# The first instructions reordered with products of ones, and a convolution that multiplies its outer taps ahead of the shift

### Which function is being tuned?

```python
for l in range(2):                                   # first block
    h = rmsnorm(x, attn_norm_g[l])                   # x * rstd * g
    proj = h @ w_in[l]
    ...                                              # two kinds of attention; latents: rmsnorm, then a product
    x = x + concatenate([ya, yb], axis=-1) @ w_out[l]

def conv3_centred(x, w):                             # along 64 neighbours, zero at both ends
    ...
    return w[0] * x_prev + w[1] * x + w[2] * x_next

# second block, even mixer, gate of width 1024
u = conv3_centred(a_c * a_x, conv_w)
y_a = a_b * u * silu(gate_a)
return concatenate([y_b, y_a], axis=-1) @ w_out
```

### What was edited?

- At the start ScalarE issues the loads in the order gcols, ident, ccols, takes a silu of one column of `ones` (which loads the table), and then turns and splits in that order; the silu of ccols comes behind four of each. The first load of X is cut in two of 256 columns each. The lists of SyncE, VectorE and TensorE follow this.
- TensorE multiplies `ones` by `ones` eight times before its first turn and three times between the first two (into AB0, whose content is not read). The twelve products of slot 0 are put in an order with those of `wl` last.
- Turns with a scale alone are scaled and rounded by one activation for each 128x256 half from the bank; VectorE takes the rest from the bank with `scalar_tensor_tensor`.
- The outer taps of the convolution are multiplied (`tap`) for both tiles ahead of the shift; TensorE adds both shifted products in one bank for each tile; VectorE adds the centre (`conv_sum`) and multiplies by `a_b` (`conv_out`).

```diff
@@
+WARM_FIRST, WARM_NEXT = 8, 3
@@ def turn_hi
-            if scale is not None:
+            if bias is not None:
...
+            elif scale is not None:
+                for j in range(n):
+                    ins = nc.scalar.activation(dst[:, j, :], bank[:, j, :], ACT.Copy, scale=scale[j])
+                ins.then_inc(xh_ready, 1)
+                return
@@ def turn_lo
+            if scale is not None:
+                for j in range(n):
+                    ins = nc.vector.scalar_tensor_tensor(out=lo[:, j, :], in0=src[:, j, :], scalar=scale[j],
+                                                         in1=hi[:, j, :].bitcast(F32), op0=ALU.mult, op1=ALU.subtract)
+                ins.then_inc(bank_free(m), 1)
+                return
@@ sync
-                    if l == 0 and p < 4:
-                        cs = slice(COLS * p, COLS * p + COLS)
-                        sp.dma_start(X[:, :, cs], x[:, :, cs]).then_inc(x_loaded[p], 16)
+                    if l == 0 and p == 0:
+                        sp.dma_start(X[:, :, 0:256], x[:, :, 0:256]).then_inc(once("x_first"), 16)
+                    if l == 0 and 1 <= p < 5:
+                        cs = slice(256 if p == 1 else COLS * (p - 1), COLS * p)
+                        sp.dma_start(X[:, :, cs], x[:, :, cs]).then_inc(x_loaded[p - 1], 16)
@@ scalar
-            first = [(gcols[:], A["gcols"]), (ccols[:], A["ccols"])]
+            act.dma_start(gcols[:], A["gcols"]).then_inc(once("gcols_loaded"), 16)
             act.dma_start(ident[:], A["ident"]).then_inc(ident_loaded, 16)
-            for dst, src in first:
-                act.dma_start(dst, src).then_inc(c_loaded, 16)
+            act.dma_start(ccols[:], A["ccols"]).then_inc(c_loaded, 16)
+            act.wait_ge(k_ready, 1)
+            nc.scalar.activation(st[:, 53:54], ones[:, 0:1], ACT.Silu)
...
                 if l == 0:
-                    act.wait_ge(c_loaded, 16 * len(first))
+                    act.wait_ge(once("gcols_loaded"), 16)
+                    for m in range(4):
+                        turn_x(l, m)
+                        hi()
+                    act.wait_ge(c_loaded, 16)
                     nc.scalar.activation(scols[:], ccols[:], ACT.Silu).then_inc(silu_c, 1)
-                    for m in range(4):
-                        hi()
-                        turn_x(l, m)
@@ vector
                 if l == 0:
                     for m in range(4):
+                        turn_x(l, m)
                         lo()
-                        turn_x(l, m)
...
-            c0, c1, c2 = (pa[:, 256 + 512 * k:768 + 512 * k] for k in range(3))
-
-            def conv(n):
-
-                t, c = n % 2, n // 2
+            centre = pa[:, 256:1280].rearrange("p (t n) -> p t n", t=TT)
+
+            def tap(c, k):
+
                 cs = slice(512 * c, 512 * c + 512)
                 dve.wait_ge(once("u_ready"), c + 1)
...
+                dst = a_x[:, :, cs] if k == 0 else Vf[:, :, cs] if k == 2 else centre
+                w = cw[k][:, cs].rearrange("p (t n) -> p t n", t=1).to_broadcast([P, TT, 512])
+                nc.vector.tensor_tensor(dst, a_c[:, :, cs], w, ALU.mult).then_inc(once("tapped"), 1)
+
+            def conv_sum(n):
+
+                t, c = n % 2, n // 2
+                dve.wait_ge(once("tapped"), 3 * c + 3)
                 dve.wait_ge(once("shifted"), n + 1)
-                nc.vector.tensor_tensor(c0, AB[0][:, :], cw[0][:, cs], ALU.mult)
-                nc.vector.tensor_tensor(c2, AB[1][:, :], cw[2][:, cs], ALU.mult).then_inc(once("shift_read"), 1)
-                dve.wait_ge(once("shift_read"), n + 1)
-                link(nc.vector.tensor_tensor(c1, a_c[:, t, cs], cw[1][:, cs], ALU.mult))
-                link(nc.vector.tensor_tensor(c1, c1, c0, ALU.add))
-                link(nc.vector.tensor_tensor(c1, c1, c2, ALU.add))
-                nc.vector.tensor_tensor(Y[:, t, 1024 + 512 * c:1536 + 512 * c], c1, a_b[:, t, cs], ALU.mult)\
-                    .then_inc(once("conv_done"), 1)
+                nc.vector.tensor_tensor(centre[:, t, :], AB[n % 2][:, :], centre[:, t, :], ALU.add).then_inc(once("shift_read"), 1)
+
+            def conv_out(c):
+
+                cs = slice(512 * c, 512 * c + 512)
+                dve.wait_ge(once("shift_read"), 2 * c + 2)
+                nc.vector.tensor_tensor(Y[:, :, 1024 + 512 * c:1536 + 512 * c], centre, a_b[:, :, cs], ALU.mult)\
+                    .then_inc(once("conv_done"), 2)
...
-                if n in (5, 7, 9, 11):
-                    conv((n - 5) // 2)
+                if n in (4, 5):
+                    tap(0, 2 if n == 4 else 1)
                 if n == 6:
                     times_x(1)
-                if n == 12:
+                if n in (7, 8, 11):
+                    tap(1, {7: 0, 8: 2, 11: 1}[n])
+                if n in (9, 12):
+                    conv_sum(2 * (n // 12))
+                    conv_sum(2 * (n // 12) + 1)
+                if n in (10, 14):
+                    conv_out(n // 14)
+                if n == 13:
                     gate_a(0)
@@ tensor
-            pe.wait_ge(ident_loaded, 16)
             pe.wait_ge(k_ready, 1)
+
+            def warm(n):
+
+                for _ in range(n):
+                    nc.tensor.matmul(AB[0][:, 0:P], ones[:], ones[:], start=True, stop=True)
...
+            warm(WARM_FIRST)
+            pe.wait_ge(ident_loaded, 16)
...
+                def first_slot():
+
+                    places = [(k, t) for k in range(KPB) for t in range(TT)]
+                    pe.wait_ge(psum_free, 1)
+                    pe.wait_ge(xh_ready, 1)
+                    pe.wait_ge(hi_ready, 1)
+                    for k, t in places:
+                        nc.tensor.matmul(L[0][:, t, :], xth[:, k, t * P:t * P + P], wh[:, 0, k, :], start=k == 0, stop=False,
+                                         skip_group_check=True)
+                    turned(pe, TURN["x", 0, 0])
...
+                    pe.wait_ge(lo_ready, 1)
...
+                    last.then_inc(split_free, 1)
...
-                for m in range(0 if l else 2):
-                    turn_x(l, m)
+                if l == 0:
+                    turn_x(l, 0)
+                    warm(WARM_NEXT)
+                    turn_x(l, 1)
                 for m in range(SLOTS):
                     if l and m < 4:
                         turn_x(l, m + 4)
-                    turned(pe, TURN["x", l, m])
-                    step(m)
+                    if l == 0 and m == 0:
+                        first_slot()
+                    else:
+                        turned(pe, TURN["x", l, m])
+                        step(m)
...
             for q in range(2 * SLOTS):
-                if q in (1, 3, 5, 7):
-                    n = (q - 1) // 2
-                    t, c = n % 2, n // 2
-                    if n:
-                        pe.wait_ge(once("shift_read"), n)
-                    pe.wait_ge(once("u_ready"), c + 1)
-                    for d in range(2):
-                        last = nc.tensor.matmul(AB[d][:, :], shifts[:, P * d:P * d + P], U[:, t, 512 * c:512 * c + 512],
-                                                start=True, stop=True)
-                    last.then_inc(once("shifted"), 1)
+                if q in (3, 7):
+                    c = q // 7
+                    pe.wait_ge(once("tapped"), 3 * c + 2)
+                    for t in range(TT):
+                        if c:
+                            pe.wait_ge(once("shift_read"), t + 1)
+                        for d, src in enumerate((ar(6144, TT, 1024), Vf)):
+                            last = nc.tensor.matmul(AB[t][:, :], shifts[:, P * d:P * d + P], src[:, t, 512 * c:512 * c + 512],
+                                                    start=d == 0, stop=d == 1)
+                        last.then_inc(once("shifted"), 1)
```

More of the change, by code:

```diff
@@ L453, in turn_hi, with turn_lo @@
             src = bank
-            if scale is not None:
+            if bias is not None:
                 T = Tb[(m - 1) % 2]
                 for j in range(n):
[L457 to L460, removed]
+                    ins = nc.scalar.activation(T[:, j, :], bank[:, j, :], ACT.Identity, scale=scale[j], bias=bias[j])
                 link(ins)
                 src = T
+            elif scale is not None:
[3 more added lines that the diff above has]
+                return
             nc.scalar.activation(dst, src[:, 0:n, :], ACT.Copy).then_inc(xh_ready, 1)
-        def turn_lo(dve, m, h, hi, lo, scaled):
+        def turn_lo(dve, m, h, hi, lo, scaled, scale=None):
             src, n = (Tb if scaled else TP)[(m - 1) % 2], hi.shape[1]
             dve.wait_ge(xh_ready, h)
+            if scale is not None:
[4 more added lines that the diff above has]
+                return
             nc.vector.tensor_tensor(lo, src[:, 0:n, :], hi.bitcast(F32), ALU.subtract).then_inc(bank_free(m), 1)
@@ L731, in attention_layer @@
                         else:
+                            act.wait_ge(once("x_first"), 16)
```

(54 more changed lines are left out.)

### What did one profiled run look like?

The page is one execution under the profiler, slowest core; times in us unless marked ns, Lnnn a source line. Parts: engine busy times, 40 slices in busy tenths (PEclk is TensorE's granted clock), DMA queues, the critical chain, the costliest instruction groups (busy, mean ns, idle before and its releaser), DMA issues.

```text
span 1730.7 us, 22292 instructions
## 1 busy us (share of the span) xinstructions
PE 1682.1 (97%) x8078; PEld 1390.5 (80%) x8078; DVE 1338.1 (77%) x1797; ACT 903.7 (52%) x1374; POOL 141.9 (8%) x202
## 2 busy tenths in 40 slices
PE   7999999999999999999999999999999999999996
PEld 6888888888888888888877878778767778878885
DVE  6978878879777879687966777778876978667766
ACT  7447564465466734555844456655533364444432
POOL 1100000001100000011211200000101101110000
PEclk9999999999999999999999999999999999999998
DMA  8956544658755545789977933334949869877653
GB/s 303 327 204 194 181 161 159 207 178 296 261 175 179 183 144 190 264 280 347 334 254 231 364 102 123 123 124 150 321 152 350 310 232 318 284 254 233 220 203 112
DMA packets 110194, 390.60 MB, mean 226 GB/s; under 512 B 16188, under 2 KB 16588, under 8 KB 108460
## 3 DMA queue, kind: packets, MB, share of 16 engines
q1 hardware_dynamic: 74672, 268.99, 44.1%
q0 software_dynamic: 27856, 101.19, 18.9%
q10 hardware_dynamic: 7566, 19.08, 3.1%
HBM read 385.02 MB, written 4.19 MB: 225 GB/s over the span
## 4 chain that ended last, share of the span: by engine, by line
PE 81%; DVE 9%; ACT 4%; issue 3%; DMA 2%; ACTq 0%; DVEq 0%; SPq 0%
PE L L339 22%; PE L L341 22%; PE L L340 22%; PE TP L443 3%; DVE wl L292 2%; ACT wh L271 1%; PE AB L1913 1%; PE AB L1840 1%; DMA stage<-in_w_stream 1%; DMA arena<-in_w_gate 1%; PE TP L1926 1%; PE AB L2213 1%; PE AB L2144 1%; DVE macc L606 1%; PE AB L1916 1%
## 5 line engine op out<-in xcount | busy, mean ns | idle before, releaser
L339 PE MATMUL L<-wh,xth 128*128 128x512 f32 (+1 forms) x1952 | 790.6, 405 | 10.4 <-DVE wl L292 4.0
L292 DVE TENSOR_TENSOR wl<-stage,wh 128x1024 fp32r<-128x1024 f32 x504 | 612.4, 1221 | 232.9 <-ACT wh L271 232.1
L271 ACT ACTIVATE wh<-stage 128x1024 fp32r<-128x1024 f32 x504 | 529.5, 1056 | 486.9 <-PE L L341 352.9
L341 PE MATMUL L<-wh,xtl 128*128 128x512 f32 (+1 forms) x1952 | 763.7, 391 | 0.0
L340 PE MATMUL L<-wl,xth 128*128 128x512 f32 (+1 forms) x1952 | 762.5, 391 | 0.0
L339 PEld LDWEIGHTS L<-wh,xth 128*128 128x128 f32 x1952 | 368.6, 189 | 88.6 <-DVE wl L292 7.8
L341 PEld LDWEIGHTS L<-wh,xtl 128*128 128x128 f32 x1952 | 368.5, 189 | 78.2
L340 PEld LDWEIGHTS L<-wl,xth 128*128 128x128 f32 x1952 | 369.2, 189 | 75.2 <-issue 4.5
L606 DVE SCALAR_TENSOR_TENSOR macc<-mstage,scols,macc 128x1024 f32<-128x1024 f32 x240 | 307.0, 1279 | 6.3 <-DMA mstage<-in_w_mod 5.5
L635 POOL DMA_DIRECT2D mstage<-in_w_mod x192 | 138.8, 723 | 1440.9 <-DVE macc L606 1003.6
L704 ACT ACTIVATE pa<-pa,st 128x128 f32<-128x128 f32 x96 | 43.0, 450 | 69.7 <-DVE st L1207 36.5
(11 more groups left out here) (222 smaller groups left out, 1326.0 us busy)
## 6 DMA issues: line engine op xcount, KB each, us to landing
stage<-in_w_stream SPq DMA_DIRECT2D x504, 512.0 KB, 4.5
mstage<-in_w_mod POOLq DMA_DIRECT2D x192, 512.0 KB, 6.2
X<-in_x SPq DMA_DIRECT2D x4, 512.0 KB, 7.8
arena<-in_ctx ACTq DMA_DIRECT2D x1, 2048.0 KB, 13.8
x_kept<-X ACTq DMA_DIRECT2D x1, 2048.0 KB, 11.1
X<-x_kept ACTq DMA_DIRECT2D x1, 2048.0 KB, 9.0
arena<-in_b_ada ACTq DMA_DIRECT2D x2, 1024.0 KB, 10.0
arena<-in_ln_g ACTq DMA_DIRECT2D x2, 1024.0 KB, 9.6
```

The source lines that it names most:

```text
L271: nc.scalar.activation(wh[:, s % SPLITS].rearrange("p a b -> p (a b)"), stage[:, s % RING, :], ACT.Copy).then_inc(hi_ready, 1)
L292: nc.vector.tensor_tensor(wl[:, s % SPLITS].rearrange("p a b -> p (a b)"), stage[:, s % RING, :], wh[:, s % SPLITS].rearrange("p a b -> p ...
L339: nc.tensor.matmul(o, xh, w[0], start=start, stop=False, skip_group_check=True)
L341: last = nc.tensor.matmul(o, xl, w[0], start=False, stop=True, skip_group_check=True)
```

### How long did it take before?

| | |
|---|---|
| median of three runs | 1738.06 us (1732.85, 1738.06, 1738.98) |
| the profiled execution's own time | 1732.64 us |
| its span | 1730.7 us |
| TensorE busy | 1682.1 us, 97% |
| VectorE busy | 1338.1 us, 77% |
| ScalarE busy | 903.7 us, 52% |
| chain that ended last | PE 81%, DVE 9%, ACT 4%, issue 3%, DMA 2% |
| DMA share, 11.04 to 25 us | 0.98 (357 GB/s) |
| DMA share, 1252 to 1284 us (the convolution) | 0.49 (159 GB/s) |

### What happened to the run time?

About level: a run takes 0.37% less time than it did.

| | before | changed |
|---|---|---|
| median of 20 runs each | 1733.45 us (1731.31 to 1739.81) | 1727.38 us (1723.18 to 1732.81) |
| ratio of the times, 95% interval | | 0.9963 [0.9956, 0.9971] |
| span of the profiled execution | 1730.7 us | 1725.7 us |
| TensorE busy | 1682.1 us | 1684.4 us |
| mean granted clock of TensorE | 0.991 | 0.990 |

The kernel is faster by 0.37%, 6.4 us of 1733.45, with 5.1 to 7.6 us as the interval (the two medians lie 6.1 us apart; the text goes by the ratio).

A forecast was written before the change was run, and what follows sets the result against it. The prediction took TensorE as the limit, busy 1682.1 of 1730.7 us. Its terms, 3.6 + 1.4 + 2.5 + 0.5 = 8.0 us off 1738.06, gave 1730.1, predicted as 1730.0 us, range 1724.5 to 1735.0.

The forecast's parts named there:

- The start: Start of the kernel: first product at about 7.4 us in place of 11.04, a gain of 3.6 us.
- That ScalarE's wait for ccols held the start: Start: ACT stood until 7.7 us for ccols, needed only by the silu; part of the start's 3.6 us.
- The clock: About 3.6 us from 11.04 at half rate cost 1.8 us; products of ones win 1.4 of it.
- Each slot has 2.7 us of TensorE work in front of the next: First slots: queues nearly full until 25 us, but each slot has 2.7 us of TensorE work before the next.
- The convolution: Shift banks: TensorE waits 2.9 us in all; two summed pairs replace four rounds, leaving 0.4, a gain of 2.5 us.
- the way to the other side: Earlier start takes the streams' slack, modulation sums hold VectorE and low halves, more waits come: 1742 us; slower 0.03.
- The turns: Turns of layer 1 and the latents drop an ACT pass; of 1.4 us of waits perhaps 0.5 goes.
- The sum: Whole kernel: 3.6 + 1.4 + 2.5 + 0.5 = 8.0 us, taken from 1738.06 us.

The follow-up runs named there:

- three other kernels with this start: The changed kernel with the convolution as before (0.9990), with the short reload of X (0.9950), and with the short squares (0.9966); ratios against the kernel before.

### Why was the prediction right in direction and range, and which of its terms missed?

**The cause.** TensorE bounds the kernel, and the change lets it begin its first product 2.9 us sooner, run slot 0 at the full clock, which brings 1.7 us more, and pass the convolution 3.07 us faster. About 2.4 us of this is given back at two places where the weights come too late. The changed kernel takes 0.9963 [0.9956, 0.9971] of the time, 6.4 us less. With the start alone it was 0.9990 [0.9978, 1.0001], with the convolution alone 0.9981 [0.9969, 0.9994]: 1.7 and 3.3 us, a sum that fits within the intervals. The convolution is the surer of the two, as its interval alone lies below 1; which is the larger the times don't show.

**The start, forecast 3.6 us for the first product, measured 2.9.** The forecast put the turned x at 5.5 us, then 0.8 us on ScalarE and the split of 1.04: 7.4 us. This step failed, as it gave the turn itself no time. The first turn starts at 5.39 us in place of 5.48, since it waits for the identity, and ScalarE's first rounding begins at 6.15. The split ends at 7.94 us. The second turn, which stands ahead of the first product in TensorE's list, waits for its half of X until 7.72 us, and the product starts at 8.14. The loads differ from one execution to the next: in three other kernels with this start the first product starts at 8.08, 8.09 and 8.89 us, and the first turn between 4.78 and 5.74, so what cutting X in halves brought isn't shown.

**That ScalarE's wait for ccols held the start: in part borne out.** The 2.9 us come in two parts, as the traces before and after show. ScalarE's first work on the path begins at 6.15 us in place of 7.70, where it had stood for ccols: 1.55 us. From there to the first product it takes 1.99 us in place of 3.34, since rounding is one step and the low halves are no longer waited for: 1.35 us. With the wait and the silu put back in front of the changed kernel, the first product started at 8.58 us, 0.44 later. That is little because ccols came 1.2 us earlier, at 6.54 us, once the loads stood in the new order, and it is less than what one and the same start varies by. So what the wait is worth in the new order of loads is known to no better than 0.8 us, and what it was worth in the old one no run shows.

**The clock, forecast 1.4 us, measured 1.7 to 1.9.** Before, products come 0.42 us apart until 14.6 us and 0.24 apart at 15.3; in the changed kernel the first four take 1.17 us. The granted clock in the profile's rows reads 1.00 for 10.5 to 14.5 us of the kernel before, so the half clock of the start is read from this spacing and not from that column. From the first product to slot 1 the kernel before takes 5.34 us and the changed one 3.64, which is the 1.7. Without the products of ones the first four products take 2.05 us, slot 0 takes 5.07, and slot 1 starts 1.87 us later; 0.44 of this stands ahead of the first product, where executions differ anyway. The Trainium skill ("TensorE: Matmul & The Clock Gate", section "Wait — 56ns, not 53.3ns?") gives 426.7 ns from start to start at 512 columns on the half clock and 215.7 ns on the full one; the trace agrees with the first (0.42 to 0.43 us) and lies above the second (0.23 us). All of the kernel's time without the ones is 0.9972 of before, 1.5 us more than with them by the two ratios, whose intervals overlap.

**"Each slot has 2.7 us of TensorE work in front of the next", so the full queues would cost nothing: this failed.** Slot 8 starts 4.61 us sooner, slot 16 only 3.48. ScalarE's splits for slots 8 and 9 waited 1.86 and 0.56 us for their blocks, so its 5.4 us of squares, table load and square root began later than TensorE's lead allowed, and slot 10 stood 0.85 us. With the squares cut to an eighth the lead at slot 16 was 4.04 us, and 0.62 us was lost from slot 8 to slot 16 in place of 1.13. The work per slot says nothing of a lump on another engine that stands between two splits. The table load in this lump takes 1.28 us, and the square root starts behind it at once (34.98 to 36.28 us). The Trainium skill ("ScalarE: Activation LUTs", section "What ACT_TABLE_LOAD costs") has the load at about 1283 ns, which agrees, and adds a drain of about 1380 ns, which this trace doesn't show.

**The convolution, forecast 2.5 us, measured 3.07.** The waits for the shift banks fell from 2.9 us to 0.4, which is the 2.5 that was forecast. The other 0.6 us is put down to two detours in place of four, as TensorE now runs eight passes in a row (their starts lie between 1255.91 and 1258.91 us) and enters and leaves such a group half as often; this is argued from the traces and not shown. With the convolution alone 3.03 us appeared.

**What the forecast left out: the stretch behind the convolution.** There ScalarE's queue reloads X (2 MB) and rows of parameters in four transfers, and the weight stream falls behind. The kernel before waited 2.0 us for it, the changed one 3.0, and the lead fell from 6.3 us to 5.1. With only 128 KB of X reloaded these waits were gone and the time was 0.9950 [0.9933, 0.9966] of before, 2.3 us less than the changed kernel's by the ratios, whose intervals overlap. That an earlier TensorE runs into full queues was named in the prediction as the way to the other side, at 12 us; it came with 1.3 us here and 1.1 at slot 10, and the sum had nothing for it.

**The turns, forecast 0.5 us, measured 0.2 to 0.5.** The lead went from 3.48 at slot 16 to 3.66 in the first attention layer and 3.95 in the second, and the waits for turned tiles from 1.4 to 1.0 us. No run changed the turns alone.

**The sum.** 8.0 us was forecast and 6.4 measured. The terms as measured, 2.9, 1.7, 3.1 and 0.2 to 0.5 less the 2.4 given back, come to 5.5 to 5.8 us, within the interval of 5.1 to 7.6. The start was forecast 0.7 too high and the give-back was left out, while the clock and the convolution were 0.3 and 0.6 too low, so the errors partly cancel. The absolute time came out at 1727.38 us and not 1730.0, because the median of three runs that it was worked from, 1738.06 us, lies 4.6 us above the median of 20, 1733.45. On a base of 1733.45 the same terms give 1725.5, 1.9 us below what was measured. A base that was too high and a gain that was too large pull opposite ways, and that they partly cancel is luck.

### What carries over to other kernels?

Time won at the start is a lead, and it is kept only to the next place where a transfer or another engine's long piece of work sets the pace: list these places ahead of the sum and price each. When the last wait of a start is taken out, the next load sets it: here ScalarE began 1.55 us sooner, and then half of X, landing at 7.7 us, held the first product. Fewer steps in a row, and an order of products in which the latest operand is used last, gave another 1.35 us. A product of ones while TensorE waits for its first data costs nothing on its path and is worth up to half the time of what follows at the half clock.

### What did the hardware show that was not expected?

TensorE falls to the half clock in mid-kernel, and at four of six places straight out of full work: near 110, 340, 469 and 695 us it was busy for all of the 3.4 us before the fall, in every trace that has one there. In the changed kernel that is 3.40 of 3.40 us at a granted clock of 0.99 from 107.1 to 110.5 us, then 0.50 for 3.4 us. The other two places follow thinner stretches, 2.64 and 0.95 us busy of 3.40 in the changed kernel. Its stretches ahead of and in these two (us, then busy time of PE, PEld, DVE, ACT and POOL with counts, granted clock, DMA share, GB/s):

```profile
994.50:997.90 3.40, 2.64 (x22) 2.56 (x23) 0.58 (x2) 0.00 (x0) 0.00 (x0) 1.00 0.30 120
997.90:1001.30 3.40, 3.40 (x13) 2.95 (x12) 2.34 (x4) 1.83 (x3) 0.00 (x0) 0.50 0.00 0
1400.70:1404.10 3.40, 0.95 (x9) 0.71 (x7) 3.03 (x6) 2.64 (x8) 0.00 (x0) 1.00 0.33 130
1404.10:1407.50 3.40, 3.15 (x8) 2.50 (x9) 3.33 (x8) 3.37 (x8) 0.00 (x0) 0.50 0.29 66
```

What makes it fall is open. The places are much the same in all executions (near 110, 340, 469, 695, 996 and 1405 us), but which of them appear, and whether for 3.4 or 6.8 us, differs: three to seven units up to 1430 us in the eight traces. Each costs up to 1.7 us, so that single spans of one kernel differ by some microseconds. In the 25 timed runs of the kernel before beside the first experiments, the two at a mean clock of 0.993 took 1733.33 and 1733.34 us and the two at 0.989 took 1737.88 and 1737.70; the clock isn't all of it, as the fastest, 1731.36, had 0.992. A gain of 1 us is not seen in single times; it is seen between two instructions that stand on the same side of such a stretch, as the 3.07 us of the convolution were.
